# Both mixture-of-experts openings reordered; the second mixer's opening with one power for two norms, columns turned by halves, two engines evicting

**Profiler page.** One profiled execution on the slowest core, in us unless ns is written; L12 is line 12 of the kernel. 1 busy time (PEld: TensorE's weight loads), 2 busy tenths in 40 slices (PEclk: granted clock), 3 DMA queues, 4 the chain that ended last, 5 costly groups with the idle time before them and its releaser, 6 DMA issues.

```text
span 2177.8 us, 22596 instructions
## 1 busy us (share of the span) xinstructions
PE 2044.9 (94%) x9550; PEld 1077.4 (49%) x9550; DVE 730.2 (34%) x1229; ACT 298.7 (14%) x654; POOL 155.5 (7%) x204
## 2 busy tenths in 40 slices
PE   5999999999999999999999999989899999989998
PEld 3644468856454333333333333333378898553333
DVE  2366858244122111111111111111269544332223
ACT  2111130121021110000111011110124121110000
POOL 3023420010000000000000000000020100000100
PEclk8999999999999999999999999999989999989999
DMA  9698610232849999999999999999932212739995
GB/s 373 265 358 325 268 54 23 67 117 73 291 159 388 406 427 428 428 428 428 428 427 427 428 427 428 428 428 428 372 115 107 88 40 98 308 140 421 421 421 229
DMA packets 92506, 648.57 MB, mean 298 GB/s; under 512 B 9384, under 2 KB 14880, under 8 KB 48336
## 3 DMA queue, kind: packets, MB, share of 16 engines
q1 hardware_dynamic: 87952, 640.37, 71.6%
q0 software_dynamic: 4448, 6.67, 1.0%
HBM read 645.92 MB, written 1.10 MB: 297 GB/s over the span
## 4 chain that ended last, share of the span: by engine, by line
PE 79%; DMA 15%; DVE 2%; ACT 2%; issue 1%; POOL 0%; SPq 0%; POOLq 0%; DVEq 0%; ACTq 0%
PE ps L219 34%; PE ps L1714 15%; PE ps L1743 7%; DMA sb<-in_w_gate_up 7%; DMA sb<-in_w_down 6%; PE ps L2632 5%; PE ps L1435 5%; PE ps L2656 3%; PE ps L1703 2%; PE ps L624 2%; PE ps L224 2%; DMA sb<-in_w_in 1%; DMA sb<-in_w_mod 1%; PE ps L641 1%; PE ps L2090 1%
## 5 line engine op out<-in xcount | busy, mean ns | idle before, releaser
L219 PE MATMUL ps<-sb 128*128 128x128 f32 (+4 forms) x3718 | 811.1, 380 | 29.9 <-ACT sb L1799 7.7
L219 PEld LDWEIGHTS ps<-sb 128*128 128x128 f32 (+1 forms) x3718 | 564.3, 193 | 263.7 <-issue 209.0
L1714 PE MATMUL ps<-sb 128*64 128x512 f32 x2048 | 448.7, 594 | 3.5 <-DMA sb<-in_w_gate_up 3.1
L1714 PEld LDWEIGHTS ps<-sb 128*64 128x64 f32 x2048 | 143.3, 137 | 306.7 <-issue 289.2
L1743 PE MATMUL ps<-sb 128*64 128x512 f32 x1024 | 232.1, 608 | 45.9 <-DMA sb<-in_w_down 22.9
L1833 DVE TENSOR_SCALAR sb<-ps 128x512 f32<-128x512 f32 x32 | 33.5, 1048 | 490.9 <-PE ps L1714 490.9
L1743 PEld LDWEIGHTS ps<-sb 128*64 128x64 f32 x1024 | 87.2, 140 | 179.9 <-issue 179.9
L1446 DVE TENSOR_TENSOR sb<-ps,sb 128x512 f32<-128x512 f32 x64 | 44.3, 692 | 377.1 <-PE ps L1743 289.2
L1799 ACT COPY sb<-ps 128x512 f32<-128x512 f32 x32 | 18.7, 585 | 786.0 <-PE ps L224 786.0
L2632 PE MATMUL ps<-sb 128*64 128x512 f32 x512 | 114.4, 600 | 4.3 <-POOL sb L2729 3.7
L1435 PE MATMUL ps<-sb 128*128 128x512 f32 x256 | 115.4, 594 | 2.0 <-DVE sb L1446 2.0
(11 more groups left out here) (352 smaller groups left out, 1181.1 us busy)
## 6 DMA issues: line engine op xcount, KB each, us to landing
sb<-in_w_gate_up SPq DMA_DIRECT2D x128, 2048.0 KB, 23.9
sb<-in_w_down SPq DMA_DIRECT2D x62, 2048.0 KB, 26.2
sb<-in_w_in SPq DMA_DIRECT2D x24, 2048.0 KB, 8.2
sb<-in_w1e SPq DMA_DIRECT2D x32, 1024.0 KB, 15.9
sb<-in_w3e SPq DMA_DIRECT2D x32, 1024.0 KB, 17.7
sb<-in_w2e SPq DMA_DIRECT2D x32, 1024.0 KB, 19.8
sb<-in_w_ada SPq DMA_DIRECT2D x24, 1024.0 KB, 8.6
sb<-in_w_mod SPq DMA_DIRECT2D x16, 1024.0 KB, 15.4
```

The lines of the kernel that those rows point to most:

```text
L219: last = te.matmul(o, l, r, start=i == 0, stop=i == len(pairs) - 1)
L1714: last = te.matmul(ps[64 * h:64 * h + 64, 512 * c:512 * c + 512], xg[k][:, t, 64 * m:64 * m + 64], w[:, at:at + 512], start=False, stop=t ...
```

**Starting point.**

| what | number |
| --- | --- |
| time, median of 3 runs | 2181.12 us |
| the profiled execution: its own time, its span | 2179.24 us, 2177.8 us |
| TensorE (PE) busy | 2044.9 us, 94% of the span |
| VectorE (DVE), ScalarE (ACT), GpSimd (POOL) busy | 730.2, 298.7, 155.5 us |
| chain that ended last, by engine | PE 79%, DMA 15%, DVE 2%, ACT 2% |
| mean granted TensorE clock | 0.979 of full speed |

**Computes.**

```python
# first block
y = sigmoid(p7) * y_mla + sigmoid(p8) * y_hg          # merge of two branches
x = x + gate1 * (y @ w_out)                           # end of the first mixer
h = rmsnorm(x, norm_ffn_g) * (1 + scale) + shift
logits = h @ w_router + b_router                      # 32 experts, top 4 of them
top_val, top_idx = top_k(logits, 4); probs = softmax(top_val)
act = x_glu * sigmoid(1.702 * x_glu) * (x_lin + 1)    # from h @ w_gate_up[e] + b_gate_up[e], clipped at 7
x = x + gate2 * sum_k probs[k] * (act @ w_down[e_k] + b_down[e_k])
x = rmsnorm(x, final_norm_g)                          # ends the first block
# second block
h = rmsnorm(x, g_mix_2) * (1 + sc1) + sh1             # the second norm in a row
proj = h @ w_in_2                                     # RWKV branch, RG-LRU branch, two gates
x = x + gt1 * (merged @ w_out_2)
h2 = rmsnorm(x, g_ffn_2) * (1 + sc2) + sh2
# one of 4 groups by h2 @ w_rg_2, in it the top 2 of 8 experts by h2 @ w_re_2
x = x + gt2 * sum_e cw[e] * ((silu(h2 @ w1e[e]) * (h2 @ w3e[e])) @ w2e[e])
out = rmsnorm(x, g_final_2) * (1 + scf) + shf
```

**Modification.**

- First mixer's end: the merge is done for each 512 columns and token block as its gate comes, not in one instruction for all; the factor 0.5 goes into the attention output. The merged rows are transposed by token block and half, ScalarE evicts them instead of VectorE, and the output product waits for each half.
- Both routings: the first token block's logits and a transpose go into the middle of the last output product; the second block's logits are split in halves. The mask of the top experts comes from `match_replace`, and the indices are found later. The ranks take two products with 64 columns in place of five with 32, and VectorE adds the first block's counts.
- First mixture: the bias products of expert 0 come ahead of the ranks; expert 0 waits for each half of its gathered columns; the turned routing weights and the output bias come after expert 0.
- Second mixer's opening: the two inverse roots become one power; transposes go by token block and half, and VectorE and ScalarE evict a half each.
- Second mixture: the first pair is gathered by itself with the direct selection, its first product starts then; the gather of the other rows comes after that, 512 columns wide, and then the pair's down product.

The core of the diff:

```diff
-            te.wait_ge(s["ymd"], 1)
-            for t in range(8):
-                o = opened(("yT", t))
...
+            def y_columns(i):
+                te.wait_ge(s["ymd"], i + 3)
+                for h in range(2):
+                    o = opened(("yT", i, h))
+                    for k in range(4):
+                        last = tr(o[:, 128 * k:128 * k + 128], ym[:, i, 4 * h + k::8])
+                    last.then_inc(is_full(("yT", i, h)), 1)
+            y_columns(0)
...
+                        if c == 0 and t % 4 == 0:
+                            te.wait_ge(*read_at(("yT", i, t // 4)))
+                        if (c, i, t) == (1, 1, 4):
+                            logits(0, 0, 0, 32)
+                            logits(0, 0, 1, 32)
+                            turn_x(0, 1, 0)
+                        last = te.matmul(o, yT[:, t, 128 * i:128 * i + 128], w[c][:, t, :], start=t == 0, stop=t == 7)
...
+                    if (c, i) == (0, 0):
+                        y_columns(1)
...
-            logits(0, 0, 32)
-            turn_x(0, 1, 0)
-            turn_x(0, 1, 1)
-            logits(0, 1, 32)
+            routed_columns(0, 32)
...
+        def routed_columns(m, wide):
+            logits(m, 1, 0, wide)
+            turn_x(m, 1, 1)
+            logits(m, 1, 1, wide)
...
-            ve.scalar_tensor_tensor(ym, yh, 0.5, ym, MUL, ADD).then_inc(s["ymd"], 1)
...
+                            ve.scalar_tensor_tensor(y, d, 0.25, y, MUL, ADD).then_inc(s["ymd"], 1)
...
-            largest(src)
+            for i in range(2):
+                ve.max(m8[:, i, :], src[:, i, :]).then_inc(dv.up(), 1)
+            settle()
+            ve.memset(m8[:, :, k:8], 3e38).then_inc(dv.up(), 1)
+            settle()
+            for i in range(2):
+                ve.match_replace(pos[:, i, :], m8[:, i, :], src[:, i, :], 3e38).then_inc(dv.up(), 1)
+            settle()
+            ve.tensor_scalar(msk, pos, 1e38, None, ALU.is_ge).then_inc(s["msk"], 1)
...
-            mm(o[:, 0:32], [(tri, msk[:, 0, :])])
-            mm(o[:, 32:64], [(ones, msk[:, 0, :]), (tri, msk[:, 1, :])])
-            mm(o[:, 64:96], [(ones, msk[:, 0, :]), (ones, msk[:, 1, :])]).then_inc(is_full(("rk", m)), 1)
+            mm(o[:, 0:64], [(tri, msk.rearrange("p i e -> p (i e)"))])
+            mm(o[:, 64:128], [(ones, msk.rearrange("p i e -> p (i e)"))]).then_inc(is_full(("rk", m)), 1)
...
         def tensor_moe1():
+            te.wait_ge(s["bd"], 32)
+            te.wait_ge(s["sq"], 12)
+            gate_up_bias(0)
             tensor_ranks(0)
             gather(0)
-            te.wait_ge(s["msk"], 2)
-            o = opened("cwT")
...
+                if p == 0:
+                    te.wait_ge(s["msk"], 2)
+                    o = opened("cwT")
...
+                if q % 2 == 0:
+                    te.wait_ge(*read_at(("ga", e // 2, q // 2)))
...
+                gp.tensor_scalar(both[:, 2 + i:3 + i], stat[:, 2 + i:3 + i], 1.0 / 1024, both[:, i:i + 1], MUL, ADD).then_inc(pl.up(), 1)
+                gp.wait_ge(s["pool"], pl.n)
+                gp.tensor_tensor(stat[:, 10 + i:11 + i], both[:, 2 + i:3 + i], half[:, 0:1], ALU.pow).then_inc(rs.up(), 1)
...
+            for i in range(2):
+                te.wait_ge(s["xn3"], i + 1)
+                for h in range(2):
+                    o = opened(("h3", i, h))
...
+                    last = ac.activation(hv[:, 4 + k, 128 * i:128 * i + 128], o[:, 128 * k:128 * k + 128], ACT.Identity,
+                                         bias=ab[:, 7, 4 + k:5 + k], scale=ab[:, 6, 4 + k:5 + k])
...
-            for b in range(4):
-                te.wait_ge(s["sel"], 16 + b + 1)
...
+            for half in range(2):
+                o = opened(("g0", half))
+                for t in range(4):
+                    last = mm(o[:, 128 * t:128 * t + 128], [(xn2[:, i, 4 * half + t, :], selw[1][:, i, :]) for i in range(2)])
+                last.then_inc(is_full(("g0", half)), 1)
+            gate_up2(0, 0)
+            te.wait_ge(s["sel"], 18)
+            for t in range(8):
+                mm(opened(("xgb", t)), [(xn2[:, i, t, :], sel4[:, :, i, :]) for i in range(2)]).then_inc(is_full(("xgb", t)), 1)
+            turn2(0)
+            down2(0, 4)
+            gate_up2(1, 2)
```

More of the change, by code:

```diff
@@ L408, in turn_x, with logits @@
             last.then_inc(is_full(("xt", m, i, c)), 1)
[L410 to L417, removed]
+        def logits(m, i, c, wide):
+            if c == 0:
+                te.wait_ge(*read_at(("cb", m)))
+                opened(("lg", m, i))
+            te.wait_ge(*read_at(("xt", m, i, c)))
+            for f in range(4 * c, 4 * c + 4):
+                last = te.matmul(P(("lg", m, i))[:, 0:wide], xT[:, f, 128 * i:128 * i + 128], wr[:, f, 0:wide],
+                                 start=f == 0, stop=f == 7)
+            if c:
+                last.then_inc(is_full(("lg", m, i)), 1)
+        def routed_columns(m, wide):
+            logits(m, 1, 0, wide)
+            turn_x(m, 1, 1)
+            logits(m, 1, 1, wide)
         def square(src, dst, width, at=0):
@@ L1184, in vector_mix1 @@
                         ve.scalar_tensor_tensor(d, Pt[:, i, :], 1.0, d, ADD, MUL).then_inc(s["mg"], 1)
-            ve.wait_ge(s["mg"], 8)
-            ve.scalar_tensor_tensor(ym, yh, 0.5, ym, MUL, ADD).then_inc(s["ymd"], 1)
[L1187 to L1191, removed]
+                        if m:
+                            y = ym[:, i, 512 * c:512 * c + 512]
+                            ve.wait_ge(s["mg"], 4 * m + 2 * c + i + 1)
+                            ve.scalar_tensor_tensor(y, d, 0.25, y, MUL, ADD).then_inc(s["ymd"], 1)
             ve.wait_ge(s["row2"], 16)
@@ L1269, in top, with places_of_top @@
         def top(k, src):
-            largest(src)
+            for i in range(2):
[7 more added lines that the diff above has]
+            ve.tensor_scalar(msk, pos, 1e38, None, ALU.is_ge).then_inc(s["msk"], 1)
+            ve.tensor_scalar(rsm[:, :, 0:1], m8[:, :, 0:1], -1.0, None, MUL).then_inc(s["top"], 1)
+        def places_of_top(k, src):
+            for i in range(2):
+                ve.max_index(ix[:, i, :], m8[:, i, :], src[:, i, :]).then_inc(dv.up(), 1)
+            settle()
+            ve.tensor_copy(idf, ix[:, :, :]).then_inc(dv.up(), 1)
+            settle()
             ve.tensor_tensor(chosen(k), iota.unsqueeze(1).unsqueeze(1).broadcast_to([128, 2, k, 32]),
@@ L1319, in compact_places @@
                                                    ALU.is_equal, ADD)
-                last.then_inc(s["sel"], 1)
+                if b == 3:
+                    last.then_inc(s["sel"], 1)
                 if b == 0:
@@ L1764, in tensor_moe1 @@
                     n += 4
+                if p == 0:
+                    te.wait_ge(s["msk"], 2)
+                    o = opened("cwT")
+                    for i in range(2):
+                        last = tr(o[0:32, 128 * i:128 * i + 128], cw[:, i, :])
+                    last.then_inc(is_full("cwT"), 1)
+                if p:
+                    turn(2 * p - 1)
+                    spread(p - 1)
+                if p < 15:
+                    gather(p + 1)
                 if p == 0:
@@ L2004, in lora_out @@
                     mm(o[:, 0:256], [(second[0:rank, 128 * f:128 * f + 128], lora[0:rank, :])]).then_inc(is_full(("lw", k, f)), 1)
[L2006 to L2012, removed]
+            for i in range(2):
+                te.wait_ge(s["xn3"], i + 1)
+                for h in range(2):
+                    o = opened(("h3", i, h))
+                    for k in range(4):
+                        last = tr(o[:, 128 * k:128 * k + 128], xn3[:, i, 4 * h + k::8])
+                    last.then_inc(is_full(("h3", i, h)), 1)
+            for h in range(2):
+                te.wait_ge(*read_at(("h3", 1, h)))
             feat2(weights(next(order), r3), [("xb", f) for f in range(4)])
@@ L2163, in tensor_mix2 @@
                     o = opened(("wo2", c, i))
-                    mm(o, [(mT[:, j, 128 * i:128 * i + 128], w[c][:, j, :]) for j in range(8)]).then_inc(is_full(("wo2", c, i)), 1)
+                    for j in range(8):
+                        if (c, i, j) == (1, 1, 4):
+                            logits(1, 0, 0, 36)
+                            logits(1, 0, 1, 36)
+                            turn_x(1, 1, 0)
+                        last = te.matmul(o, mT[:, j, 128 * i:128 * i + 128], w[c][:, j, :], start=j == 0, stop=j == 7)
+                    last.then_inc(is_full(("wo2", c, i)), 1)
                     if (c, i) != (0, 0) and (c, i) != (1, 1):
                         turn_x(1, 0, i)
[L2167 to L2170, removed]
+            routed_columns(1, 36)
         def scalar_gate(k, blocks):
@@ L2216, in scalar_mix2 @@
                 ac.activation(ps[:, 2048:3072], xn3[:, i, :], ACT.Square, accum_out=stat[:, 2 + i:3 + i]).then_inc(sq.up(), 1)
+            for i in range(2):
+                o = filled(ac, ("h3", i, 1))
+                for k in range(4):
```

(127 more changed lines are left out.)

127 lines of the change are left out of this document (54 added, 73 removed).

**After the run.** The kernel now needs 0.61% less time.

The changed kernel takes 2168.05 us, the median of four runs (2166.86 to 2168.76 us); the kernel before, run beside it, takes 2180.49 us (2179.25 to 2184.19). The ratio is 0.9939, with a 95% interval of 0.9925 to 0.9953: 12.4 us or 0.6% faster. The profiled execution took 2168.22 us, with a span of 2166.9 us against 2177.8 and a mean granted clock of 0.983 against 0.979.

A forecast was written before the change was run, and what follows sets the result against it. Bound by TensorE in the mixers and second mixture, by weight transfers late in the first mixture. Gains of 11 us (first mixer and mixture), 3 us (second mixer) and 4 us (second mixture) sum to 18 us: 2163 us, 2156 to 2172.

The forecast's parts named there:

- The first mixer's end, 6.6 us less wait and 2 us of clock: Between gate products and output product: early merge of block 0 saves 6.6 us; shorter pause spares about 2 of 16.57 us.
- the collision with transfers: Slower case, chance 0.02: early start collides with transfers, w_out's second half stalls TensorE, first mixture returns 11 us: 2187 us.
- Mask, ranks and selection some 2 us shorter, bias and routing weights 2.1 us off the path to expert 0: First mixture's opening: mask, ranks and selection shorten by some 2 us; bias and routing weights leave expert 0's path, 2.1 us.
- Split logits and the later routing weights cost about 1 us: First routing and mixture: splitting the logits and turning the routing weights later would cost about 1 us together.
- The transfer-bound mixture passes an earlier start on: First mixture: its weight stream runs on slots TensorE frees, so an earlier first expert moves all of it; 11 us summed.
- Second mixer, 3 us: Second mixer's opening: power chain loses about 1.5 us, overlapped evictions about 2 us; feature products start 3 us earlier.
- Second mixture, 4 us: Second mixture's opening: selection, last eviction, window copies and down product's wait hide, gaining 4 us despite a new 32-pass gather.

**Why the prediction was right, and where its sum was off.**

The measured cause is that TensorE waits less where one stage hands over to the next, and that this is carried to the end. With the first mixer's end alone put back into the changed kernel (one merge, transposes by column, eviction by VectorE) it took 2175.12 us instead of 2168.05; with the second mixture's opening alone put back (all rows gathered before the first pair) 2173.88 us. These two, 7.1 and 5.8 us, are as large as the whole gain of 12.4 us; what the other parts gained was lost again at two places. Against the kernel before, their ratios were 0.9984 and 0.9970, with intervals clear of the changed kernel's 0.9939.

- *Direction and time: right.* 2163 us was forecast, within 2156 to 2172; 2168.05 was measured. The sum forecast was 18 us, and 12.4 came by the medians; between the two traced executions the change gives 9.4 us, since 1.45 of their 11 us lie ahead of it.
- *The first mixer's end, 6.6 us less wait and 2 us of clock: right.* From the gate products' end to the output product lay 7.97 us and now 1.22 (580.45 to 581.67 us). The product's first two parts took 16.57 us and now 14.2 (7.10 and 7.13); TensorE idled 0.37 us ahead of them, and the clock stayed at 1.00, where it was 0.50 from 590 to 595 us before. Between the two parts lie 1.4 us, of which 0.48 are a wait for the second half of the output weights: the collision with transfers that was named as a sign of being wrong is there, but small.
- *Mask, ranks and selection some 2 us shorter, bias and routing weights 2.1 us off the path to expert 0: too much.* From the second block's logits on VectorE to the gather lay 4.97 us (625.98 to 630.95) and now 4.39 (618.14 to 622.53). The mask comes sooner, but expert 0's bias products stand ahead of the ranks on TensorE, took 2.3 us, and the ranks wait for them: the bias moved on the path and did not leave it. From the end of the second block's logits to expert 0 lay 13.3 us and now 10.0, so 3.3 us came of 4.1.
- *"Split logits and the later routing weights cost about 1 us": this is the step that failed.* The split logits alone cost 1.3 us (from the start of the output product's last part to the end of the logits 11.8 us before, 13.1 now), and the later routing weights 5.0 us. Moving these behind expert 0 took two transposes (0.2 us) off the path to it and put the output bias (8 products with 32 rows) directly ahead of expert 1's bias (8 more). The granted clock fell at the end of the first eight, was 0.50 from 651 to 660 us, through the other eight and the first 5 us of expert 1's products, and experts 0 and 1 end 29.7 us apart instead of 24.8: 5.0 of 9.7 us gone, 3.5 of them by the clock and 1.5 by the transposes and a new wait of 1.15 us for VectorE. With VectorE's order changed so that TensorE did not wait there, the clock still fell (expert 1's products 16.05 us, kernel 2167.83 us), so that wait is not what brings the low clock. With the output bias moved behind expert 1, expert 1 took 13.88 us, expert 2 took 15.89 us instead, and the kernel 2165.33 us (0.9937 of the kernel before, which the changed kernel's 0.9939 cannot be told from): the low clock moved with the narrow products. With the old order (output bias, gather, bias) expert 1 took 13.91 us in three traces of three, but executions spread from 2160 to 2171 us, and expert 2 was slow in two of the three. So the order of the products decides whether expert 1 runs at the low clock. That the narrow products do it by their 32 rows is argued, not shown: no run changed the rows alone. What brings the low stretch at expert 2 is open.
- *The transfer-bound mixture passes an earlier start on: right.* 4.8 us were gained at expert 1's end and 4.6 at the last sum, 890 us later, at an unchanged 427 GB/s; with the first mixer's end put back, 6.8 us at expert 0 were still 6.5 at the end of the mixture. The stream waits for slots that TensorE frees, so it moves as a whole. The Trainium skill (DMA: Bandwidth & Descriptors, Where 436 GB/s comes from) puts the ceiling of the path into SBUF at 435.2 GB/s, and says that for loads from HBM a limit of about 358 GB/s binds first; the trace's 427 lies just under the former and above the latter, so it does not bear the second out.
- *Second mixer, 3 us: 1.9 us as forecast, 0.9 us by luck.* The opening got 1.9 us shorter, not 3, since the second block's eviction by ScalarE (two times 1.5 us in a row) ended last. The first feature products took 61.71 us instead of 62.64, with a clock of 0.87 in their first 11 us instead of 0.78; the forecast had no such term.
- *Second mixture, 4 us: right at the opening, not at the end.* 4.1 us were gained between the second mixer's output product and the third pair, and 2.1 given back, because TensorE caught up with the weight stream at about 2055 us. With 15.7 MB less to load there, TensorE had no idle time from 1941 to 2140 us and the kernel took 2163.60 us. That this mixture's steady pairs run so near the stream was missed: the sum called it bound by TensorE, although the trace before shows a DMA share of 1.01 and 421 GB/s from 1948 to 2150 us.

Of the clock, the Trainium skill (TensorE: Matmul & The Clock Gate, What's actually happening) says that a monitor of how busy the array has been switches it between 1.2 and 2.4 GHz. The trace shows these two levels, 0.50 and 1.00, and the fall came while TensorE was busy in the profile for 4.00 of 4.00 us (647 to 651 us, mean clock 0.89).

**What to carry to other kernels.**

Start a stage with the part of its input that is ready first, and put the rest of the preparation behind the first large product: that was worth 7 and 6 us at two openings. When small products are moved out of the way, look at what they then stand next to: here two sets of narrow products in a row ahead of a large one came with a low clock, and with a new wait, which together cost 5.0 us, where the move had spared 0.2 us. Before pricing a gain in a stage, ask how far its steady part is from the weight stream, since a gain of TensorE there lasts only until it catches up.

**What was not expected of the hardware.**

Sixteen products with 32 rows each, in a row and with TensorE fully busy in the profile, came with a fall to half the clock in all six traces where they stood together (651 to 660 us in the changed kernel), and the large products behind them took 15.29 to 16.59 us instead of 13.9. A gather of 128 columns between the two sets of eight took that away at that place in three traces of three. A low clock came without the sixteen too: expert 2 was slow in two of those three traces, with eight such products and a wait of 2 us ahead of it. Executions of one kernel with that older order lay 11 us apart (2160.29 to 2171.38 us), and traces of it differ by where the clock was low: expert 2 took 13.88 us in the execution of 2160.29 us, 15.21 us in that of 2163.81 us and 16.35 us in that of 2170.96 us. The kernel before, which has that order too, lay between 2173.52 and 2184.19 us in all its executions.
